# Block-sparse attention in a two-layer decoder trunk: one row of score steps, sums of squares one step behind each projection, 128-partition mask rows, and value copies on DVE

## The diff under test

All steps of all heads become one row, g = 0 to 319, so the scores of the next head's first two steps stand ahead of the last two steps of a head, and a head's last tails stand in the next head's steps. Piece 8 and 9, which were empty but for pairs, go: the order is pieces 0 to 7, then 10 to 18, at even steps 0 to 32. The pair's sum, Ln and Exp of tile n stand at step 2n+1, its scaling on DVE at step 2n+2. An output bank is asked for ahead of its first matmul and not two at once. The mask matmul reads all 128 partitions of `oh8` and `rh`, and the rows from 8 on of both are zero. The values are copied by DVE.

```diff
-        def pieces_at(i):
-            return range(-(-i * NPC // 38), min(NPC, -(-(i + 1) * NPC // 38)))
+        NG = NH * NW
+        order = [*range(8), *range(10, NPC)]
+        def piece_at(i):
+            return order[i // 2] if i % 2 == 0 and i // 2 < len(order) else None
+        def pair_at(i):
+            return i // 2 if i % 2 and i // 2 < 8 else None
...
-                if not first and 1 <= p <= 8:
-                    pe_pair(hh, p - 1)
...
-                        mm = T.matmul(PS[x][:, m0:TT], lhsT=oh8[0:8, kt // 2, :], rhs=rh[0:8, b, (J - 2) * TT + m0:(J - 1) * TT],
+                    mm = T.matmul(PS[x][:, m0:TT], lhsT=oh8[:, kt // 2, :], rhs=rh[:, b, (J - 2) * TT + m0:(J - 1) * TT],
...
-                    for p in pieces_at(i) if hh + 1 < NH else ():
-                        pe_piece(hh + 1, p)
+                if g + LA < NG:
+                    scores(g + LA)
+                if hh + 1 < NH and piece_at(i) is not None:
+                    pe_piece(hh + 1, piece_at(i))
+                if hh + 1 < NH and pair_at(i) is not None:
+                    pe_pair(hh + 1, pair_at(i))
...
+                for u in range(max(0, kt - 4 * J), 4):
+                    if kt == 0 and u % 2 == 0:
+                        xo[u // 2], free = psr.take('o', hh, 2 * J + u // 2, of=(0, 1))
...
-                A.copy(out=vh[:, b, g4 * 4:(g4 + 1) * 4, 0:HD], in_=PS[psr.slot('v', hh, g4)][:].rearrange("p (a b) -> p a b", b=HD)
-                       ).then_inc(*act_v.up(hh, g4))
...
+                if hh + 1 < NH and piece_at(i) is not None:
+                    act_piece(hh + 1, piece_at(i))
+                if hh + 1 < NH and pair_at(i) is not None:
+                    act_pair(hh + 1, pair_at(i))
...
+                V.tensor_copy(out=vh[:, b, g4 * 4:(g4 + 1) * 4, 0:HD],
+                              in_=PS[psr.slot('v', hh, g4)][:].rearrange("p (a b) -> p a b", b=HD)).then_inc(*r.up(hh, 'v', g4))
...
-            V.tensor_copy(out=oh8[0:8], in_=cst[0:8, CO['id8']:CO['id8'] + 8].unsqueeze(2).to_broadcast([8, 8, 128])
+            V.memset(rh[:], 0.0).then_inc(*dv_pj.up())
+            V.tensor_copy(out=oh8[:], in_=cst[:, CO['id8']:CO['id8'] + 8].unsqueeze(2).to_broadcast([128, 8, 128])
...
+                if hh + 1 < NH and pair_at(i - 1) is not None and i:
+                    dv_pair(hh + 1, pair_at(i - 1))
+                if hh + 1 < NH and piece_at(i) is not None:
+                    dv_piece(hh + 1, piece_at(i))
```

More of the change, by code:

```diff
@@ L1610, in pe_D, with scores @@
                 pe_piece(0, p, True)
-            for hh in range(NH):
+            def scores(g):
+                hh, i = g // NW, g % NW
                 b = hh % 2
[L1614 to L1628, removed]
-                        mm = T.matmul(PS[x][:, m0:TT], lhsT=oh8[0:8, kt // 2, :], rhs=rh[0:8, b, (J - 2) * TT + m0:(J - 1) * TT],
[L1630 to L1639, removed]
-                    for p in pieces_at(i) if hh + 1 < NH else ():
-                        pe_piece(hh + 1, p)
-                    if kt == 0:
[L1643 to L1664, removed]
@@ new lines, in scores @@
+                J, kt = work[i]
+                lo = c_low(i)
+                x, free = psr.take('s', hh, i, of=(2, 3, 4))
+                if free:
+                    T.wait_ge(*free)
+                if i == 0:
+                    T.wait_ge(*dv_pj.at(hh, 'C', 7))
+                m0 = lo if kt < 4 * J else 256
+                masked = J >= 2 and kt <= 4 * J + 1
+                mm = T.matmul(PS[x][:, lo:TT], lhsT=kT_[:, b, kt * 128:(kt + 1) * 128], rhs=qT_[:, b, J * TT + lo:(J + 1) * TT],
+                              start=True, stop=not masked, skip_group_check=True)
@@ L1665, in pe_D @@
+            for hh, jq, g in late:
+                pe_tail(hh, jq)
             T.wait_ge(*d_wo.at(NC8 - 1))
@@ L1729, in act_D @@
                 act_piece(0, p, True)
[L1730 to L1753, removed]
@@ new lines, in probs @@
+            def probs(g):
+                hh, i = g // NW, g % NW
+                J, kt = work[i]
+                lo = c_low(i)
+                s, free = ptr_.take(hh, i)
+                if free:
+                    A.wait_ge(*free)
+                A.wait_ge(*pe_s.at(hh, i))
+                parts = [(lo, TT, 4 * J + 3 - kt)]
+                if hh == 0:
+                    parts = [(max(lo, q), q + 256, 4 * J + 2 + q // 128 - kt) for q in (0, 256) if lo < q + 256]
+                for a, z, d in parts:
+                    ex = A.activation(out=pt_[:, s, a:z], in_=PS[psr.slot('s', hh, i)][:, a:z], func=AF.Exp,
+                                      bias=cst[:, CO['ab'] + hh * 17 + d:CO['ab'] + hh * 17 + d + 1])
+                ex.then_inc(*act_p.up(hh, i))
+                psr.done(('s', hh, i), act_p)
@@ new lines, in mask, with tail @@
+            def mask(g):
+                hh, i = g // NW, g % NW
+                J, kt = work[i]
+                if kt < 4 * J:
+                    return
+                s, lo = ptr_.slot(hh, i), c_low(i)
+                V.wait_ge(*act_p.at(hh, i))
+                V.tensor_tensor(out=pt_[:, s, lo:lo + 128], in0=pt_[:, s, lo:lo + 128], in1=tri_bf[:],
+                                op=ALU.mult).then_inc(*dv_at.up(hh, 'tri', i))
+            def tail(hh, jq):
+                V.wait_ge(*pe_tr.at(hh, jq))
+                V.tensor_copy(out=ao[:, hh, jq * 256:(jq + 1) * 256], in_=PS[psr.slot('tr', hh, jq)][:].bitcast(BF16)[:, 0:256]
+                              ).then_inc(*dv_at.up(hh, 'ao', jq))
+                psr.done(('tr', hh, jq), dv_at)
@@ L1862, in dv_D @@
+            for hh, jq, g in late:
+                tail(hh, jq)
             for tt in range(NTT):
```

170 lines of the change are left out of this document (94 added, 76 removed).

## The program it belongs to

```python
q = rms_norm(qkv[:, :, 0], q_gain).transpose(0, 2, 1, 3)
k = rms_norm(qkv[:, :, 1], k_gain).transpose(0, 2, 1, 3)
v = qkv[:, :, 2].transpose(0, 2, 1, 3)
...
k_mean = jnp.mean(k_blocks.astype(jnp.float32), axis=3)
gate = jnp.einsum('bhsd,bhnd->bhsn', q.astype(jnp.float32), k_mean)
gate = jnp.where(fully_past, gate, NEG_INF)
_, sel_idx = lax.top_k(gate, k_sel_n)
...
s_own = (jnp.einsum('hqd,hkd->hqk', q_c, k_own).astype(jnp.float32) * scale
         - slopes[:, None, None] * dist_own.astype(jnp.float32))
s_own = jnp.where(dist_own >= 0, s_own, NEG_INF)
...
logits = jnp.concatenate([s_sel.reshape(N_HEADS, Q_CHUNK, k_sel_n * MOBA_BLOCK), s_own], axis=-1)
probs = jax.nn.softmax(logits, axis=-1).astype(v.dtype)
...
return o @ w_o
```

## Baseline

| what | value |
|---|---|
| runs of the kernel before | 2752.59, 2764.35, 2926.36 us; median 2764.35 |
| profiled execution | 2765.79 us |
| its span, slowest core (core 3) | 2764.6 us |
| spans of all cores | 2744.7 to 2764.6 us |
| granted clock of all cores | 0.824 to 0.829 |
| PE, DVE, ACT, POOL busy | 72%, 31%, 30%, 14% of the span |

### Its profile

The page is one execution under the profiler, slowest core; times in us unless marked ns, Lnnn a source line. Parts: engine busy times, 40 slices in busy tenths (PEclk is TensorE's granted clock), DMA queues, the critical chain, the costliest instruction groups (busy, mean ns, idle before and its releaser), DMA issues.

```text
span 2764.6 us, 34341 instructions; the slowest of 8 cores (2744.7 to 2764.6 us)
## 1 busy us (share of the span) xinstructions
PE 1980.8 (72%) x11120; PEld 1008.9 (36%) x11120; DVE 868.0 (31%) x1887; ACT 837.6 (30%) x1386; POOL 387.9 (14%) x467
## 2 busy tenths in 40 slices
PE   3999992852379995467577787877894369994456
PEld 1344440310145553233143444434431245552223
DVE  1321103431433321443422223232234433331433
ACT  2311015221122221333544445444502122221333
POOL 0010003210300002143000000000101210012143
PEclk9999995875689997577678889878897689997577
DMA  9899999995169997411237675674873169997343
GB/s 222 178 130 155 136 143 143 124 153 136 69 205 295 313 316 194 133 61 62 23 44 102 81 94 81 86 91 75 107 119 125 61 198 320 321 312 197 116 127 117
DMA packets 125932, 412.23 MB, mean 149 GB/s; under 512 B 34864, under 2 KB 34992, under 8 KB 101168
## 3 DMA queue, kind: packets, MB, share of 16 engines
q0 software_dynamic: 64352, 188.76, 43.2%
q1 hardware_dynamic: 60816, 220.06, 25.0%
q10 hardware_dynamic: 576, 1.05, 0.1%
HBM read 427.39 MB, written 205.78 MB: 229 GB/s over the span
## 4 chain that ended last, share of the span: by engine, by line
PE 61%; DMA 11%; DVE 9%; issue 7%; ACT 6%; POOL 2%; SPq 1%; DVEq 0%; another core or an unknown queue 0%; ACTq 0%; POOLq 0%
PE ps L867 9%; PE ps L549 8%; PE ps L1561 6%; PE ps L879 5%; PE ps L1433 4%; PE ps L537 4%; DMA xt<-xsd 4%; DMA gb<-ysd,slots 3%; PE ps L1586 3%; PE ps L789 3%; PE ps L1654 3%; PE ps L1673 2%; PE ps L1624 2%; DMA xsd<-xrow,slots 2%; PE ps L1629 2%
## 5 line engine op out<-in xcount | busy, mean ns | idle before, releaser
L867 PE MATMUL ps<-xTT,ring 128*128 128x384 bf16 (+1 forms) x2304 | 354.8, 315 | 6.3 <-DMA ring<-w,ov 3.9
L867 PEld LDWEIGHTS ps<-xTT,ring 128*128 128x128 bf16 x2304 | 216.4, 99 | 143.4 <-issue 7.4
L1561 PE MATMUL ps<-xgD,wh 128*128 128x512 bf16 x512 | 165.9, 483 | 95.2 <-DVE q L1768 76.5
L1742 ACT ACTIVATE pt<-ps,cst_s 128x512 bf16<-128x512 f32 (+1 forms) x352 | 192.5, 586 | 130.8 <-PE ps L1629 74.2
L549 PE MATMUL ps<-glu,dg 128*128 128x512 bf16 x992 | 217.4, 382 | 6.3 <-DVE dg L639 6.3
L1415 PE MATMUL ps<-cst_s,gb 128*128 128x128 f32 x256 | 62.1, 424 | 205.3 <-DVE gb L1476 205.3
L424 PE MATMUL ps<-sq,ones_bf 128*128 128x512 bf16 x160 | 85.5, 560 | 143.7 <-ACT sq L441 81.4
L879 PE MATMUL ps<-ring,hdn 128*128 128x512 bf16 x800 | 181.3, 383 | 3.9 <-DVE hdn L1178 3.9
L486 POOL DMA_DIRECT2D w<-w_moe x96 | 49.9, 520 | 939.0 <-PE ps L1654 562.2
L441 ACT ACTIVATE sq<-h 128x512 bf16<-128x512 f32 x192 | 113.3, 623 | 224.8 <-PE ps L792 131.2
L1178 DVE TENSOR_TENSOR hdn<-ps,sgs 128x384 bf16<-128x384 f32 (+1 forms) x144 | 75.9, 528 | 301.8 <-PE ps L867 279.2
(11 more groups left out here) (214 smaller groups left out, 2616.3 us busy)
## 6 DMA issues: line engine op xcount, KB each, us to landing
w<-w_moe POOLq DMA_DIRECT2D x96, 1024.0 KB, 29.9
ring<-w SPq DMA_DIRECT2D x96, 1024.0 KB, 16.4
ysd<-ysb SPq DMA_DIRECT2D x96, 512.0 KB
xt<-xsd SPq DMA_DIRECT2D x32, 768.0 KB, 17.3
xsd<-zt SPq DMA_DIRECT2D x16, 1024.0 KB, 6.9
ysd<-zt SPq DMA_DIRECT2D x9, 1024.0 KB, 128.7
yT<-h SPq DMA_DIRECT2D x32, 256.0 KB, 2.7
h<-xT SPq DMA_DIRECT2D x28, 256.0 KB, 18.6
```

Of the source, the lines that this page charges most:

```text
L867: mm = T.matmul(PS[b][:, 0:n], lhsT=wsl(l, e, j, k, hc * 128, 128), rhs=xTT[:, e % 2, k, 0:n], start=k == 0, stop=k == NC8 - 1)
L1561: mm = T.matmul(PS[i][:], lhsT=wh[:, b, j, k, :], rhs=xgD[:, k, tts(tt)], start=k == 0, stop=k == NC8 - 1)
L1742: ex = A.activation(out=pt_[:, s, a:z], in_=PS[psr.slot('s', hh, i)][:, a:z], func=AF.Exp, bias=cst[:, CO['ab'] + hh * 17 + d:CO['ab'] + h ...
```

## A guess before measuring

PE was taken to set the pace of the attention passes, by work and waits. Seven passes saving 166 us, plus 8.6 in the last, less 5 for late wo, took 170 from 2765.8: 2596 us, range 2555 to 2690.

## Timing with the edit

Run time went down by 4.5%.

| what | before | changed |
|---|---|---|
| runs on the same chip, median (range) | 2767.36 us (2752.59 to 2926.36) | 2709.62 us (2636.59 to 2776.52) |
| ratio, 95% interval | | 0.9552 [0.9475, 0.9628] |

In most runs of the changed kernel the cores of one die ran longer at a lower granted clock, which any kernel here can meet; the ratio leaves those runs out (2636.59 and 2640.51 us are left), and the profile is read on core 6, which lies on the other die.

A forecast was written before the change was run, and what follows sets the result against it.

The forecast's parts named there:

- Bank waits: At the projections, PE waits for DVE to free one of two banks; claimed 12.6 us a pass go.
- Waits for the square: At each sum of squares, PE now waits for the square of the projection just finished; 2.6 us a pass.
- The gate: Gate matmuls, moved to one step behind the last sum, wait 2.4 us a pass instead of 1.6.
- One row: At a head's end, the transposes' 10.8 us and about half of L1654's 12.7 go; 1.0 us a pass kept.
- Masks: Mask matmuls on 128 partitions save 5.0 us a pass, at the score before a mask and the mask.
- The Trainium skill's rule on weight loads: Load time goes by columns, not rows, so wider masks gain nothing: 40 us later, 2636 us; masks rival's chance 0.10.
- Values: Four value copies a pass, moved to DVE at 0.68 us each, costed at nothing.
- Clock: Low clock level costs 5.0 us a pass instead of 12.1, with one fall, at the gate.
- The rival in which the clock stays at 0.84: Low level stays as now, 10.9 us a pass and 7.2 in the last: 45 later, 2641 us; chance 0.16.
- A pass and the last pass: Attention head passes take 57.6 us instead of 81.3, the last, without projections, 29.4 instead of 38.0.
- `wo` 5 us late: Transfers of wo, issued as the last pass begins, behind the casts, put the output projection 5 us late.
- DMA is next: Casts stretch by a quarter, 63 us a pass, leaving some 32 us of queue ahead of wo: 2628 us; chance 0.08.

The follow-up runs named there:

- casts_early: The changed kernel with eight of the 48 weight casts issued when the attention stage begins, then five a pass instead of six: 2594.99 us, ratio 0.9371.
- head_ends: casts_early with each head's tails finished before the next head's first scores, as before the change: 2619.49 us, ratio 0.9447.
- early_masks8: casts_early with the mask matmuls back on 8 partitions: 2630.08 us, ratio 0.9497.
- before_masks128: The kernel before the change, with the 128-partition mask matmul alone added: 2711.71 us, ratio 0.978.
- gate_later: casts_early with the gate and the value pieces one slot, two steps, later: 2579.23 us, ratio 0.9313.
- sums_ahead: gate_later's order plus five casts held behind wo, each sum one step later ahead of the next projection, scaling ahead of DVE's triangle: 2568.41 us, ratio 0.9259.

## Afterwards

### Why the prediction was right, and where it was not

**Bank waits.** Right: they are gone, and bringing them back costs 13.4 us a pass.

**Waits for the square.** Forecast 2.6 us a pass, measured 3.4 (3.2 in `casts_early`). Right in kind. In the pass shown the three steps with a mask left 0.18 to 0.29 us, near the 0.19 that was set; the five without one left 0.51 to 0.69 where 0.40 was set. One reason stands in the rows: the score ahead of a sum was counted as 0.21 us, and some of these scores have only 128 columns.

```profile
1528.81 0.38 PE L1608 MATMUL ps<-sq,ones_bf 128*128 128x512 bf16 x1 [0.69 <-ACT sq L1707]
...
1534.81 0.22 PE L1628 MATMUL ps<-qT,kT 128*128 128x128 bf16 x1
1535.59 0.38 PE L1608 MATMUL ps<-sq,ones_bf 128*128 128x512 bf16 x1 [0.56 <-ACT sq L1707]
```

**The gate.** Forecast 2.4, measured 17.1 / 7 = 2.4.

**One row.** The transposes' 10.8 us fell to 2.7. Forecast with L1654's half 10.8 + 12.7 - 7 = 16.5 us over seven passes, and `head_ends` gives 7 x 3.1 = 22; its granted clock of 0.92 against 0.95 is part of that.

**Masks.** Forecast 5.0 us a pass; 4.9 (`early_masks8`) and 5.8 (`before_masks128`), each with some clock in it. The change between 8-row and 128-row weights costs, at the mask and at the matmul behind it. "TensorEngine Tiling (Array Packing)" of the Trainium skill, section "Key Properties", says that a change of the tiling mode drains the engine; the traces fit that, with 0.31 and 0.32 against 0.21 and 0.22 in kernels that differ in nothing else. No row here names a tiling mode, and whether a drain or the uncovered load of 0.09 us makes up the extra 0.10 stays open. The Trainium skill's rule on weight loads, which the prediction set against it, holds here for the load alone, 0.09 us with 8 rows and 0.10 with 128; what changed is when the load starts.

**Values.** Forecast nothing; 58.1 against 58.2.

**Clock.** Forecast 5.0 us a pass; at 0.95 it is (1 - 0.95) x 58.2 = 2.9. The 0.58 behind the gate, from which the 5.0 was worked out, was read beside narrow masks; beside wide ones it is 0.72 to 0.86. The rival in which the clock stays at 0.84 is out.

**A pass and the last pass.** Forecast 57.6 and 29.4; measured 58.0 to 58.2 and 29.3 (1825 to 1854.3). The pass of `casts_early` has 51.6 us busy, 5.0 more than the 46.6 of work, and waits of 3.2 (square), 2.4 (gate), 0.6 (values) and 0.4 (transposes). Only 2.9 of the 5.0 are clock. The other 2.1 are, by my estimate, the ends of the instructions ahead of some 13 waits a pass: such a one is busy for its whole 0.38 us and was counted as 0.21. So the closeness of 57.6 is in part luck, as the errors nearly cancel. Undone one by one, the sums (13.4), the masks (4.9) and the row (3.1) give 21.4 of the 23.1 us that a pass became shorter.

**What failed: `wo` 5 us late.** It was 36.8 us late, and `wh`, to which no cost was given, 12.2. 31.8 + 12.2 + 7 x 0.5 = 47.5, and 46 are missing; the cores read differ by some us outside the passes, so the agreement is no closer than that. The wrong step was to keep the casts' 50 us of DMA a pass from the share of 0.62 when the passes became shorter: 84 GB/s at 0.62 is 135 GB/s at a full share, and the full queue moved 113. At that rate the issues of a pass are 63 us of DMA in a pass of 58. The times from issue to landing (least, median, most) show the queue, before and after:

```profile
DMA to landing us min/median/max: 21.6/26.1/31.1
DMA to landing us min/median/max: 28.5/36.8/63.5
```

The slowest transfer of `wo` landed 32.4 us later after its issue. The time that the last pass left for it fell by 11.8 us (38.9 us from its last issue to the end of the pass before, 27.1 now), and before some 7.8 us of it had been spare: 32.4 + 11.8 - 7.8 = 36.4. The rival "DMA is next" had this mechanism, and its 63 us a pass and 32 us of queue are what came, though the stretching by a quarter was a guess. It had a chance of 0.08, which was too low, and left out the shorter last pass and `wh`. The end of the range, 2690, covered the time.

The rate could have been read before the change. Behind the last pass of before, with `wo` landed and only casts in the queue, a full share moved 112 GB/s:

```profile
2005.00:2020.00 15.00, 15.00 (x62) 6.44 (x63) 4.84 (x7) 1.26 (x2) 0.00 (x0) 0.89 1.00 112
```

Not settled: why the casts move no more than that. Full stretches that hold `wo` too were faster: 127 in the last pass of before, 120 and 124 after. No run tests the mix.

### What to carry to other kernels

When a stage is made shorter, divide the bytes that it must move by the rate of a full queue in the same trace, with the same kind of transfer in it, and not by the rate at a partial share; if that comes near the new length, price what is issued last in that queue. While one resource is the end, undoing a good edit on another looks free: test an edit's worth on a version where the first is out of the way. A matmul with a few rows among matmuls of 128 rows can cost more than a wide one padded with zeros.

### What the runs showed of the hardware

The DMA rate of a full queue was lower than the partial share suggested: 84 GB/s at 0.62 and 103 at 0.80 would be 135 and 129 at a full share, but it was 113 in the passes.

The weights of an 8-row matmul among 128-row ones were not loaded ahead: the load started with its matmul, where a 128-row load started 0.21 us before. The score ahead and the mask took 0.31 and 0.32 us instead of 0.21 and 0.22.

The clock still fell behind the gate after the change, with the PE busy nearly all the time. `sums_ahead`, 12 us behind a gate:

```profile
1581.20:1593.20 12.00, 12.00 (x111) 10.53 (x112) 4.43 (x21) 3.52 (x7) 1.05 (x2) 0.72 0.41 70
```

Before, with narrow masks, the same stretch shows 0.50 to 0.62 behind six of seven gates; in `gate_later`, with the gate two steps later, it shows 1.00 behind two of seven. What brings the level down there, no run here tells.
